# One decoder step on one core: routing by token halves, the norm's scale and bias moved onto columns and gathered rows

**Profiler page.** How to read it: one execution, slowest core, us unless ns; L and a number is a source line. 1 busy time by engine, 2 the same in 40 slices (tenths; PEclk the granted TensorE clock), 3 DMA queues, 4 the chain that set the end, 5 groups by cost and what they waited for, 6 DMA issues and landing times. The chain is left out here.

```text
span 1608.0 us, 21166 instructions
## 1 busy us (share of the span) xinstructions
PE 1528.4 (95%) x8724; PEld 933.3 (58%) x8724; DVE 517.8 (32%) x873; ACT 454.6 (28%) x881; POOL 16.0 (1%) x21
## 2 busy tenths in 40 slices
PE   8887969999999999997999999989999999999995
PEld 6876744445454454444989999855444454544542
DVE  2654461112111111115645565461111121211214
ACT  3344321212112121125454455422121121121211
POOL 0110000000000000000000000000000000000000
PEclk9998979999999999998999999999999999999998
DMA  6354395999999999995577774476999999999990
GB/s 227 102 186 192 106 386 228 396 407 415 409 406 405 419 398 420 396 399 136 215 205 165 183 190 111 161 316 244 402 398 421 402 415 413 399 413 415 399 365 28
DMA packets 85904, 494.17 MB, mean 307 GB/s; under 512 B 9291, under 2 KB 26251, under 8 KB 31276
## 3 DMA queue, kind: packets, MB, share of 16 engines
q1 hardware_dynamic: 85804, 492.75, 80.0%
HBM read 491.57 MB, written 1.15 MB: 306 GB/s over the span
## 5 line engine op out<-in xcount | busy, mean ns | idle before, releaser
L1499 PE MATMUL psum<-ring,m_X 128*64 128x512 f32 x2048 | 465.9, 597 | 0.0
L1499 PEld LDWEIGHTS psum<-ring,m_X 128*64 128x64 f32 x2048 | 136.0, 137 | 228.1 <-issue 220.6
L1520 PE MATMUL psum<-ring,m_s_s_hid 128*64 128x512 f32 x1024 | 230.7, 592 | 0.9 <-ACT m_s_s_hid L1323 0.9
L1389 DVE SCALAR_TENSOR_TENSOR m_s_s_act<-m_s_s_sig,m_s_slot_gate,psum 128x256 f32<-128x256 f32 x64 | 30.7, 480 | 486.6 <-ACT m_s_s_sig L1312 486.6
L1520 PEld LDWEIGHTS psum<-ring,m_s_s_hid 128*64 128x64 f32 x1024 | 73.2, 137 | 146.6 <-issue 145.2
L1399 DVE TENSOR_TENSOR m_s_y_lo<-psum,m_s_y_hi 128x512 fp32r<-128x512 f32 x128 | 88.5, 692 | 159.8 <-ACT m_s_y_hi L1331 159.8
L1331 ACT ACTIVATE m_s_y_hi<-psum 128x512 fp32r<-128x512 f32 x128 | 76.5, 597 | 156.8 <-PE psum L1520 156.8
L1470 PE MATMUL psum<-m_s_pick,xh 128*128 128x256 f32 x512 | 104.3, 285 | 6.9 <-DVE m_s_pick L1379 6.9
L1528 PE MATMUL psum<-m_s_y_hi,m_s_pickT 128*128 128x512 f32 x256 | 108.0, 422 | 1.7 <-DVE m_s_y_lo L1399 1.7
L1470 PE MATMUL psum<-m_s_pick,xl 128*128 128x256 f32 x512 | 103.3, 283 | 0.0
L1528 PE MATMUL psum<-m_s_y_lo,m_s_pickT 128*128 128x512 f32 x256 | 100.8, 394 | 0.0
(11 more groups left out here) (248 smaller groups left out, 1728.4 us busy)
## 6 DMA issues: line engine op xcount, KB each, us to landing
ring<-in_moe_w_gate SPq DMA_DIRECT2D x128, 1024.0 KB, 12.6
ring<-in_moe_w_up SPq DMA_DIRECT2D x128, 1024.0 KB, 14.6
ring<-in_moe_w_down SPq DMA_DIRECT2D x128, 1024.0 KB, 8.8
raw<-in_b_w_in_parts SPq DMA_DIRECT2D x24, 1536.0 KB, 8.0
raw<-in_a_w_q SPq DMA_DIRECT2D x8, 1024.0 KB, 5.3
a_wo<-in_a_w_o SPq DMA_DIRECT2D x8, 1024.0 KB, 8.0
b_bias<-bias_lines SPq DMA_DIRECT2D x16, 384.0 KB, 9.8
b_wo<-in_b_w_o SPq DMA_DIRECT2D x4, 1024.0 KB, 13.2
```

The costliest lines, as they stand in the source:

```text
L1389: dve.scalar_tensor_tensor(out=av[:, :], in0=sig[:, :], scalar=gsl[:, p.b:p.b + 1], in1=psum[:, 4 + p.b, D_EXPERT:], op0=ALU.mult, op1=ALU ...
L1499: last = pe.matmul(psum[half(x), 4 + p.b, :].rearrange("p (i f) -> p i f", i=2), X[:, p.qb, k, 2 * p.b + x, :], ring[:, at:at + 2, k * D_E ...
L1520: last = pe.matmul(psum[half(x), 6 + m, :], hid[:, j, half(x)], down_weights(p.slot, x, j, m), start=(j == 0), stop=(j == 1))
```

**Timings so far.**

- time, median of 3 runs: 1605.84 us (1604.26 to 1608.3)
- the profiled execution: time, span: 1609.62 us, 1608.0 us
- PE busy: 1528.4 us (95%)
- weight loads on PE: 933.3 us (58%)
- DVE busy: 517.8 us (32%)
- ACT busy: 454.6 us (28%)
- bytes moved: 494.17 MB, mean 307 GB/s
- mean granted TensorE clock: 0.974
- gather, xh part (L1470): 512 matmuls, 104.3 us busy
- gate/up (L1499): 2048 matmuls, 465.9 us busy

**Computes.**

```python
h = layer_norm(DN_ALPHA * h + mix, ln_g[layer, 0], ln_b[layer, 0])   # (h - mu) * rsqrt(var + eps) * g + b
ff = moe(h, ...)
h = layer_norm(DN_ALPHA * h + ff, ln_g[layer, 1], ln_b[layer, 1])

def moe(h, w_router, e_bias, ...):
    scores = sigmoid(tok @ w_router)
    choice = scores + e_bias
    grp_score = top_k(choice.reshape(n_tok, 8, 8), 2)[0].sum(-1)
    _, gi = top_k(grp_score, 4)
    ...                                   # experts outside the four groups are masked out
    _, eidx = top_k(choice, 8)
    gate = take_along_axis(scores, eidx); gate = gate / sum(gate) * 2.5
    return grouped_experts(tok, eidx, gate, ...) + swiglu(tok, ws_gate, ws_up, ws_down)
```

**Patch.**

- The norm in front of routing only centres and divides on DVE. Scale and bias by columns are applied by ACT where the turned columns leave PSUM, and by ACT and DVE where gathered tokens leave PSUM; one such copy becomes four (columns) or two (gathered tokens), one for each column group.
- The rows of h that the closing norm needs get scale and bias in the last but one pair of the expert loop (DVE, `row_gain`), from rows that are loaded late in the loop.
- xh and xl keep the order of h; the gather reads them at a stride of 8 elements instead.
- Choice is made by halves of the tokens, each as soon as its scores are there; the best four groups come from a sorted maximum and a replace instead of pairwise ranks.
- Picks, gathers and copies of the first quad, the gates and the rest of the shared expert's gate/up stand in front of the branch; the latter are interleaved with the gathers.

```diff
+            def norm(self, dve, a):
+                dve.wait_ge(self.y_ready, a + 1)
+                for n in range(2):
+                    sums = self.next_step(dve.scalar_tensor_tensor(
...
+                dve.wait_ge(self.sq_done, a + 1)
+                root = self.next_step(dve.reciprocal(self.rstd[:, a:a + 1], self.rstd[:, a:a + 1]))
+                dve.wait_ge(self.step, root)
+                dve.tensor_scalar(h[:, a, :], h[:, a, :], self.mv[:, a, 0:1], self.rstd[:, a:a + 1], ALU.subtract, ALU.mult)\
+                   .then_inc(self.cn_done, 1)
+
+            def choose(self, dve, a):
+                sc, ch, mk = self.sc[:, a, :], self.ch[:, a, :], self.mk[:, a, :]
+                gs, g8, gm, pen = self.gs[:, a, :], self.g8[:, a, :], self.gm[:, a, :], self.pen[:, a, :]
+                dve.wait_ge(self.r_in, 96)
+                dve.wait_ge(self.re_done, a + 1)
+                self.link(dve, dve.tensor_scalar(sc, sc, 1.0, None, ALU.add))
+                self.link(dve, dve.reciprocal(sc, sc))
+                self.link(dve, dve.tensor_tensor(ch, sc, self.eb[:, :], ALU.add))
+                for g in range(N_GROUPS):
+                    ins = dve.max(self.m8[:, a, g, :], ch[:, g * GROUP:(g + 1) * GROUP])
+                    if g < N_GROUPS - 1:
+                        self.links += 1
+                        ins.then_inc(self.rc, 1)
+                self.link(dve, ins)
+                self.link(dve, dve.tensor_tensor(gs, self.m8[:, a, :, 0], self.m8[:, a, :, 1], ALU.add))
+                self.link(dve, dve.max(g8, gs))
+                self.link(dve, dve.tensor_scalar(g8[:, TOPK_GROUPS:], g8[:, TOPK_GROUPS:], -TAKEN, None, ALU.max))
+                self.link(dve, dve.match_replace(gm, g8, gs, TAKEN))
+                self.link(dve, dve.tensor_scalar(pen, gm, TAKEN, MASKED, ALU.is_gt, ALU.mult))
+                grouped = ch.rearrange("p (g e) -> p g e", g=N_GROUPS)
+                self.link(dve, dve.tensor_tensor(grouped, grouped, pen.unsqueeze(2).broadcast_to([P, N_GROUPS, GROUP]), ALU.add))
+                self.link(dve, dve.max(self.top8[:, a, :], ch))
+                self.link(dve, dve.match_replace(mk, self.top8[:, a, :], ch, TAKEN))
+                self.link(dve, dve.tensor_scalar(mk, mk, TAKEN, None, ALU.is_equal))
+                dve.sem_inc(self.mk_done, 1)
+
+            def slots(self, dve):
+                dve.wait_ge(self.sl_mm, 1)
+                dve.scalar_tensor_tensor(out=slot_of[:, :, :], in0=psum[:, 4:6, 0:N_EXPERTS], scalar=1.0, in1=self.mk[:, :, :], op0=ALU.add, op1=ALU.mult).then_inc(self.rc, 1)
+
...
+            def gates(self, dve, step, done):
+                gt, gsum, ginv = self.gt, self.gsum, self.ginv
+                dve.tensor_tensor(gt[:, :, :], self.sc[:, :, :], self.mk[:, :, :], ALU.mult).then_inc(step, 1)
...
+            def most_chosen(self, dve, step, done):
+                dve.tensor_reduce(self.most[:, :], psum[0:1, 0, N_EXPERTS:2 * N_EXPERTS], AX.X, ALU.max).then_inc(step, 1)
+                dve.wait_ge(step, done + 1)
+                return dve.tensor_copy(most_tokens[self.l][:, :], self.most[:, :])
+            def rows_low(self, dve, a):
+                return dve.tensor_tensor(xl[:, a, :], h[:, a, :], xh[:, a, :].bitcast(F32), ALU.subtract)
...
+                self.norm(dve, 0)
+                self.norm(dve, 1)
+                if self.in_line:
+                    dve.wait_ge(self.xrh, 1)
+                    self.rows_low(dve, 0)
+                self.choose(dve, 0)
+                self.choose(dve, 1)
+                if not self.in_line:
+                    dve.wait_ge(self.xrh, 1)
+                    self.rows_low(dve, 0)
+                self.slots(dve)
...
                 def columns(a):
+                    if a == 0:
+                        act.wait_ge(self.r_in, 96)
...
-                        act.activation(xT_now[:, 4 * q:4 * q + 4, a * P:a * P + P],
-                                       psum[:, 4 + i, :].rearrange("p (k t) -> p k t", k=4), ACT.Copy).then_inc(self.xf_done, 1)
+                        for k in range(4):
+                            at = 4 * q + k
+                            act.activation(xT_now[:, at, a * P:a * P + P], psum[:, 4 + i, k * P:k * P + P], ACT.Identity,
+                                           scale=row_cols[:, 0, at:at + 1], bias=row_cols[:, 1, at:at + 1]).then_inc(self.xf_done, 1)
 
                 def rows_high(a):
-                    act.wait_ge(self.y_ready, TC)
-                    act.wait_ge(self.ln_done, a + 1)
-                    act.activation(xh[:, a, :, :], h[:, a, :].rearrange("q (p k) -> q k p", k=KC), ACT.Copy).then_inc(self.xrh, 1)
+                    act.wait_ge(self.cn_done, a + 1)
+                    act.activation(xh[:, a, :], h[:, a, :], ACT.Copy).then_inc(self.xrh, 1)
...
                 root(0)
+                if self.in_line:
+                    rows_high(0)
                 columns(0)
                 root(1)
                 odds(0)
-                rows_high(0)
                 columns(1)
                 odds(1)
+                if not self.in_line:
+                    rows_high(0)
                 rows_high(1)
+
+            def shared(self, pe, a, ks):
...
+                for k in ks:
+                    last = pe.matmul(psum[:, 2 * a + 1, :].rearrange("p (i f) -> p i f", i=2), xT_now[:, k, a * P:a * P + P],
+                                     ring[:, 0:2, k * D_EXPERT:(k + 1) * D_EXPERT], start=(k == 0), stop=(k == KC - 1))
+                return last
 
             def pe(self, pe):
                 def turned(a):
-                    pe.wait_ge(self.ln_done, a + 1)
+                    pe.wait_ge(self.cn_done, a + 1)
...
                 def scores(a):
-                    pe.wait_ge(self.xf_done, 2 * a + 2)
                     for k in range(KC):
+                        if k % 4 == 0:
+                            pe.wait_ge(self.xf_done, KC * a + k + 4)
...
+                before, mk = self.before, self.mk
...
+                first, second = (psum[:, 4 + a, 0:N_EXPERTS] for a in range(TC))
+                every = psum[0:1, 0, N_EXPERTS:2 * N_EXPERTS]
...
                 turned(0)
-                pe.wait_ge(self.r_in, 80)
+                pe.wait_ge(self.r_in, 96)
                 scores(0)
-                shared(0, range(0, 4))
                 turned(1)
-                shared(0, range(4, 6))
+                self.shared(pe, 0, range(0, 2))
                 scores(1)
-                shared(0, range(6, KC))
-                shared(1, range(0, 6))
+                self.shared(pe, 0, range(2, 4))
                 pe.wait_ge(self.mk_done, 1)
-                pe.wait_ge(self.re_done, TC)
-                before, mk = self.before, self.mk
-                first, second = (psum[:, 2 * a, 0:N_EXPERTS] for a in range(TC))
-                pe.matmul(first, before[:, 0, :], mk[:, 0, :], start=True, stop=True).then_inc(self.sl_mm, 1)
+                pe.matmul(first, before[:, 0, :], mk[:, 0, :], start=True, stop=True)
                 pe.matmul(second, before[:, 1, :], mk[:, 0, :], start=True, stop=False)
-                pe.matmul(second, before[:, 0, :], mk[:, 1, :], start=False, stop=True).then_inc(self.sl_mm, 1)
-                pe.wait_ge(self.xf_done, 4)
-                for a in range(TC):
-                    last = pe.matmul(psum[0:1, 6, 0:N_EXPERTS], before[:, 1, 0:1], mk[:, a, :], start=(a == 0), stop=(a == TC - 1))
-                last.then_inc(self.sl_mm, 1)
-                shared(1, range(6, KC))
+                pe.matmul(every, before[:, 1, 0:1], mk[:, 0, :], start=True, stop=False)
+                self.shared(pe, 0, range(4, 6))
+                pe.wait_ge(self.mk_done, TC)
+                pe.matmul(second, before[:, 0, :], mk[:, 1, :], start=False, stop=True)
+                pe.matmul(every, before[:, 1, 0:1], mk[:, 1, :], start=False, stop=True)\
+                  .then_inc(self.sl_mm, 1)
...
+                    def load_rows():
+                        sp.wait_ge(gu_done, 2 * NP - 2)
+                        for i, name in enumerate(("ln_g", "ln_b")):
+                            sp.dma_start(rows[:, i, :], t[name][l, 0].partition_broadcast(P)).then_inc(rows_in, 16)
+
+                    load_after(sp, gu_done, [(y_done if u % 3 == 2 else gu_done, 60) for u in range(6)], load_rows)
...
+                            at = 2 * r + k
+                            act.activation(X[:, qb, at, :, :].rearrange("p c s -> p (c s)"), R0[:, k * SEQ:(k + 1) * SEQ], ACT.Identity,
+                                           scale=row_cols[:, 0, at:at + 1], bias=row_cols[:, 1, at:at + 1]).then_inc(sm["x_act"], 1)
+
...
-                        shared()
-                        x_out(0, 0, 0)
-                        x_out(0, 0, 2)
...
+                    x_out(0, 0, 0)
+                    x_out(0, 0, 2)
+                    shared()
...
```

(158 more changed lines are left out.)

184 lines of the change are left out of this document (50 added, 134 removed).

**Outcome.** The kernel now needs 6.5% more time.

The changed kernel takes 1710.46 us (median of 4 runs, 1709.12 to 1711.19) against 1605.12 us before (median of 4): a ratio of 1.0645, 95% interval 1.0632 to 1.0658. It is slower by about 105 us.

What follows compares the result with a forecast made beforehand. TensorE was taken to be busy throughout the expert loops, work unchanged, so only the stretches from norm to first gate/up could move: -7.2 - 5.1 + 2.5 = -9.8 us, giving 1596 us, range 1585 to 1603.

Steps and rivals of the forecast that it cites:

- the cost of the strided loads: Gather's stationary columns at stride eight, 1,024 loads: nothing in the sum; if 0.03 us each, +31 us, one chance in twelve.
- The heads: From each layer's norm to its first gate/up matmul: net -7.2 us in layer 0, -5.1 us in layer 1.
- Layer 0's turning: Layer 0's head: with scale, bias and DMA waits behind it, the columns start about 3.9 us earlier.
- The gathers: Heads, choice by halves: gathers start 14.3 us earlier in layer 0 (from 224), 12.2 us in layer 1 (from 1075).
- The shared expert's steps behind the first gather: Both heads: eight shared-expert steps now between gathers and gate/up take back about 7.1 us per layer.
- The terms against it: Branch no longer overlapping waiting, low rows before the first gather, late gain passes and a megabyte of rows: +2.5 us together.
- The scale and bias of the rows: Late in each expert loop: four passes of gain of 1.23 us, mostly hidden, within the +2.5 us.

**Why the prediction was wrong.**

**The main cause.** The change stores the rows that the gather reads (xh, xl) in the order of h and lets each gather matmul load its 128 stationary columns at a stride of 8 elements (32 bytes). With that alone put into the kernel before, the time went from 1608.38 to 1715.15 us; with that alone taken out of the changed kernel it fell from 1710.46 to 1602.98 us. The step from one gather matmul to the next grew from 0.12 to 0.24 us, some 0.11 us net for each of 1,024, in loops where TensorE is busy all the time. Loads of an operand at stride 8 follow one another only every 0.24 us, and this is hidden only behind a stream as long: in rows of 32 matmuls at the full granted clock, stride 8 cost 0.013 us a matmul over stride 2 with 512 moving columns, and 0.12 us with 256.

The Trainium skill, "Advanced Engine Details and Errata", section SBUF Cachelines, says that SBUF is read in lines of 16 bytes and that at least two hits on a line are needed for full pace. For the stationary operand the runs agree: with fp32r elements, stride 2 (two per line) ran at 0.12 us, stride 4 and 8 (one per line) at 0.23 and 0.24 us, and stride 3 between them at 0.176 us. For the moving operand they differ from it: stride 2 was already at 0.226 us.

**The step that failed.** The prediction put the cost of the strided loads at nothing in its sum. It named this very risk, sized it at 0.03 us a load or 31 us, gave it one chance in twelve, and forecast 1596 us. Measured, the term is 0.11 us a load and 107 us in all. No row gave the 0.03 us. The nothing in the sum and the small chance rested on one reading: the transposes of h, whose data have the same stride of 8, passed at 0.12 us each. That reading was true and did not carry over. In a row of 32 transposes by themselves, the data at stride 8 took 0.11 us, as at stride 1, and the form of the load (128x64 where 64 columns were transposed) showed that the data were indeed the loaded operand; in a row of 32 ordinary matmuls with 256 moving columns, the same stride took 0.24 us.

Why a transpose is exempt was not settled. The transposes were fp32, the gather's operands fp32r, but the type is not the reason: in a row of 32 plain fp32 matmuls, which TensorE runs as 64 instructions, stride 8 took 15.1 us where stride 1 took 13.8. That is 0.236 us an instruction, nearly the same as for fp32r at stride 8.

A faint caution could be had from the trace of the kernel before: the loads of transposes took 140 ns without a stride (those of the picks) and 199 ns with one (those of h). The length of a load did rise with the stride, only the pace did not. It was no more than a hint, since the gather's loads without a stride took 192 ns there too. The pace in a stream of transposes was read as the pace in any stream.

**The heads, where the mechanism was right.** The norm's scale and bias off the turning's path, choice by halves and the early quad were forecast to bring the first gate/up matmul 7.2 us earlier in layer 0 and 5.1 us in layer 1. In the changed kernel with the rows stored in blocks again they brought 6.3 and 6.1 us: 12.4 us in all, for 12.3 forecast. The parts agree less closely than the sum. Layer 0's turning began 4.3 us earlier (203.74 for 207.99, 0.4 of it from an earlier start of the norm), for 3.9 forecast. The gathers began 12.8 us earlier in layer 0 (225.51 for 238.29), for 14.3 forecast, and 12.4 us earlier in layer 1, counted from the attention's last matmuls, for 12.2. The shared expert's steps behind the first gather took back 6.5 and 6.3 us, for 7.1 forecast in each. Layer 0 fell 0.9 us short and layer 1 went 1.0 us beyond, so that the sum came out within 0.1 us is luck. In the changed kernel as timed, with the stride, the first gather of layer 0 began at 226.72 us.

**The terms against it.** They were put at 2.5 us and are 3.9 us in the two loops (500.8 for 498.3 and 499.7 for 498.3 us). The scale and bias of the rows, 5.07 us of VectorE in the last but one pair, was thought mostly hidden. In layer 1 it is; in layer 0 it follows 3.36 us of splitting weights, and TensorE waits 1.63 us where it waited 0.30. The prediction had no term for the rest: every pair of experts takes some 0.05 us longer, 1.4 us a loop, whose cause stays open. The whole of the change without the stride measures 0.9962 (0.9950 to 0.9975) of the kernel before, 5 to 6 us, where 9.8 us had been summed. Between the two profiled executions it is 8.9 us of span, but of the kernel before one of the slower executions was profiled and of the other the fastest.

**The copies with scale and bias.** They became two instructions, 0.99 us together on VectorE in place of 0.69, and they are not the loss: with them in place and the stride gone the kernel took 1602.98 us against 1608.38. The most that they can cost in the loops is the 0.05 us a pair above.

**What to carry to other kernels.**

Before a layout is changed so that TensorE loads a stationary operand at a stride, count the matmuls that stand on a busy TensorE and price each as the longer of its load and its stream: at strides of 4 to 8 fp32r elements a load came every 0.23 to 0.24 us here, so 256 moving columns (0.12 us) no longer covered it. The pace of transposes did not carry over to matmuls; take a pace from the same kind of instruction, or measure a row of 32 by itself. A pass on ScalarE or VectorE that puts the data in blocks once (on VectorE 2.0 us for a half against 1.2, here) is cheap against 1,024 strided loads.

**What the runs showed of the hardware.**

- fp32r matmuls, 256 moving columns, by stride of the stationary operand: 0.12 us at 1 and 2, 0.176 at 3, 0.233 at 4, 0.228 at 6, 0.24 at 8, all at a granted clock of 1.00.
- The same by stride of the moving operand: 0.12 us at 1, 0.226 at 2, 0.233 at 4, 0.218 at 8; with 512 columns at stride 4, 0.46 us.
- Stationary operand with 512 moving columns: 0.233 us at stride 2, 0.235 at 4 and 0.246 at 8.
- At a granted clock of 0.50, matmuls at stride 8 kept their pace of 0.24 us (128 columns in the row by itself, 256 in the gather), while the gather without a stride slowed from 0.12 to 0.21 us a matmul. So the stride cost 0.12 us at the upper clock level and 0.03 us at the lower.
- fp32 transposes of 128 columns: 0.11 us at stride 1 and at stride 8, and 0.12 us at stride 2.
